# Differential attention in an encoder block on eight cores: maps combined in one vector operation, squares summed in a free part of a score bank, four key buffers, one DMA transpose per 128x4096 map

### What does this kernel compute?

```python
def diff_attention(q, k, v, lam):        # 6 heads, 2 maps of head dim 128 per head, values 256 wide
    def one_block(qblk):
        sc = jnp.einsum('bqhcd,bkhcd->bhcqk', qblk, k).astype(jnp.float32) * scale
        p = jax.nn.softmax(sc, axis=-1)
        a = (p[:, :, 0] - lam * p[:, :, 1]).astype(v.dtype)
        return jnp.einsum('bhqk,bkhe->bqhe', a, v)

def reference(...):
    h = rmsnorm(x, g_mix)
    z = h @ w_in                                   # q | k | v | fourier | gate_a | gate_f
    ...
    o = diff_attention(partial_rope(q), partial_rope(k), v, lam)
    o = rmsnorm(o, g_subln) * (1.0 - LAMBDA_INIT)  # over the 256 value columns, eps 1e-5
    merged = sigmoid(gate_a) * (o @ w_attn_branch) + sigmoid(gate_f) * (fourier_mix(f) @ w_four_branch)
    x = x + merged @ w_out
    x = x + (silu(h2 @ w_gate) * (h2 @ w_up)) @ w_down      # h2 = rmsnorm(x, g_ffn)
    return rmsnorm(x, g_final)
```

### What was edited?

- The two weighted maps were combined as `p1/s1 + p2*(c/s2)` in one multiplication of p2 (two halves) and one multiply-add (two halves). Now it is one multiply-add per half, `p1 + p2*(c*s1/s2)`, and the row scale 1/s1 is left out: the norm over the value columns cancels it, but for eps.
- So that eps is right, `dg` = diag(256 eps s1^2) is built on VectorE for each map (128x128), and a third matmul with ones adds it to the sum of squares.
- The sum of squares goes to bank 2 (the last third of a score bank, which the 1024-wide part leaves free), at step 8 of the item instead of inside the first gate projection. The score matmuls of step 10 wait for its logarithm.
- The second copy of the output (`copy_out(i - 1, 1)`) stands between the two halves of the item's last combining, instead of behind both.
- Four key buffers instead of three, values in two halves with transposes of their own, two gate weight buffers instead of four, one transpose per 128x4096 map instead of two of 128x2048.
- Gate work ends at slot 9 instead of 10 in items with two gates, and the three-gate items are 8 instead of 9; the work banks simply alternate.

```diff
@@ -668,104 +668,70 @@
 
     n_items = 24
     want = [6] + [2] * 23
-    for i in range(9):
-        want[1 + (i * 23) // 9] += 1
+    for x in range(8):
+        want[1 + (x * 23) // 8] += 1
     rest = 64 - sum(want)
     gate = 0
-    side = 0
+    slots = [[[] for _ in range(24)] for _ in range(n_items + 1)]
     uses = []
-    slots = [[[] for _ in range(24)] for _ in range(n_items + 1)]
...
     def spread(i, lo, hi, atoms):
         for x, atom in enumerate(atoms):
             slots[i][lo + x * (hi - lo) // len(atoms)].append(atom)
 
...
     for i in range(n_items + 1):
...
+        lead = 24 if i == 0 else 9 if count == 2 else 10
+        outs = list(range(gate, gate + count))
+        gate += count
+        uses += [('g', o) for o in outs]
+        spread(i, 0, lead, [('g', o, k) for o in outs for k in range(16)])
+        if i > 0:
+            uses += [('v', i - 1, 0), ('v', i - 1, 1)]
+            spread(i, lead, 24, [('v', i - 1, x // 32, x % 32) for x in range(64)])
+    bank = {key: x % 2 for x, key in enumerate(uses)}
+    before = {key: uses[x - 2] if x >= 2 else None for x, key in enumerate(uses)}
+    return slots, bank, before
 
 
 def attention_stage(g):
     nc, sig, dsig, pb = g.nc, g.sig, g.dsig, g.pb
-    slots, gate_bank, ss_bank, val_bank, before = attention_plan()
+    slots, side, before = attention_plan()
     s_ = Space(nc, "c_", 0, 212832)
-    kT = [s_.take(f"k{i}", [128, S_FULL], BF16) for i in range(3)]
-    vh = s_.take("v", [128, 32, 256], BF16)
+    kT = [s_.take(f"k{i}", [128, S_FULL], BF16) for i in range(4)]
+    vh = [s_.take(f"v{j}", [128, 32, 128], BF16) for j in range(2)]
     qh = [s_.take(f"q{i}", [128, 2, 512], BF16) for i in range(2)]
     p1 = [s_.take(f"pa{i}", [128, S_FULL], BF16) for i in range(3)]
     p2 = s_.take("pb", [128, S_FULL], BF16)
     aT = [s_.take(f"at{i}", [128, 32, 512], BF16) for i in range(2)]
     h1 = s_.take("h1", [128, 16, 2, 512], BF16)
-    gw = [s_.take(f"gw{i}", [128, 16, 128], BF16) for i in range(4)]
+    gw = [s_.take(f"gw{i}", [128, 16, 128], BF16) for i in range(2)]
     go = [s_.take(f"go{i}", [128, 512], F32) for i in range(2)]
     oo = s_.take("oo", [128, 2, 512], F32)
     sq = s_.take("sq", [128, 2, 512], BF16)
     rstd = s_.take("rstd", [128, 512], F32)
     on = s_.take("on", [128, 2, 512], BF16)
     ones = s_.take("ones", [128, 128], BF16)
+    dg = [s_.take(f"dg{i}", [128, 4, 128], BF16) for i in range(3)]
+    eye = s_.take("eye", [128, 128], F32)
     sums = [s_.take(f"sm{i}", [128, 2, 4], F32) for i in range(2)]
     small = [s_.take(f"ss{i}", [128, 8], F32) for i in range(2)]
...
     score_bank = [g.ps[:, 0:3, :].rearrange("p a b -> p (a b)"), g.ps[:, 3:6, :].rearrange("p a b -> p (a b)")]
     wb = [pb[6], pb[7]]
-
...
+    ssb = pb[2]
+    SS_SLOT = 8
+
...
     N = 24
     G = 4 * N
@@ -803,8 +770,6 @@
         old = before[key]
         if old[0] == 'g':
             return gcopied.when(old[1])
...
@@ -818,13 +783,15 @@
             i, qt = n // 4, n % 4
             mm = 2 * (i // 4) + c
             if part == 0:
-                w.wait_ge(*k_in[mm % 3].when(mm))
+                w.wait_ge(*k_in[mm % 4].when(mm))
                 w.wait_ge(*q_in[i % 2].when(i))
             if T >= 2:
                 w.wait_ge(*exped.when(T - 2))
+            if T >= 48 and T % 24 == SS_SLOT + 2:
+                w.wait_ge(*inv.when('ln', T // 24 - 2))
             lo, hi = PART[part]
             for x in range(lo, hi, 512):
-                ins = e.matmul(score_bank[T % 2][:, x - lo:x - lo + 512], lhsT=qh[i % 2][:, c, qt * 128:(qt + 1) * 128], rhs=kT[mm % 3][:, x:x + 512], start=True, stop=True)
+                ins = e.matmul(score_bank[T % 2][:, x - lo:x - lo + 512], lhsT=qh[i % 2][:, c, qt * 128:(qt + 1) * 128], rhs=kT[mm % 4][:, x:x + 512], start=True, stop=True)
             ins.then_inc(*scored.mark(T))
 
         def atom(a):
@@ -833,52 +800,61 @@
                 m, j = o // 2, o % 2
                 if k == 0:
                     w.wait_ge(*h1_in.end())
-                    w.wait_ge(*gw_in[m % 4].when(m))
+                    w.wait_ge(*gw_in[m % 2].when(m))
                     if before[('g', o)] is not None:
                         w.wait_ge(*bank_free(('g', o)))
-                ins = e.matmul(wb[gate_bank[o]][:], lhsT=gw[m % 4][:, k, :], rhs=h1[:, k, j, :], start=k == 0, stop=k == 15, skip_group_check=True)
+                ins = e.matmul(wb[side[('g', o)]][:], lhsT=gw[m % 2][:, k, :], rhs=h1[:, k, j, :], start=k == 0, stop=k == 15, skip_group_check=True)
                 if k == 15:
                     ins.then_inc(*gated.mark(o))
-            elif a[0] == 'v':
+            else:
                 i, j, kt = a[1], a[2], a[3]
                 if kt == 0:
-                    w.wait_ge(*v_in.when(i // 4))
+                    w.wait_ge(*v_in[j].when(i // 4))
+                    w.wait_ge(*bank_free(('v', i, j)))
+                if j == 0 and kt == 0:
                     for qt in range(4):
                         w.wait_ge(*tr[(4 * i + qt) % 3].when(4 * i + qt))
-                    w.wait_ge(*bank_free(('v', i, j)))
-                ins = e.matmul(wb[val_bank[i][j]][:], lhsT=vh[:, kt, j * 128:(j + 1) * 128], rhs=aT[i % 2][:, kt, :], start=kt == 0, stop=kt == 31, skip_group_check=True)
+                ins = e.matmul(wb[side[('v', i, j)]][:], lhsT=vh[j][:, kt, :], rhs=aT[i % 2][:, kt, :], start=kt == 0, stop=kt == 31, skip_group_check=True)
                 if kt == 31:
                     ins.then_inc(*valued.mark(i, j))
-            else:
-                i = a[1]
-                bank = wb[ss_bank[i]]
-                w.wait_ge(*sqd.when(i))
-                w.wait_ge(*bank_free(('s', i)))
-                e.matmul(bank[:], lhsT=ones[:], rhs=sq[:, 0, :], start=True, stop=False, skip_group_check=True)
-                e.matmul(bank[:], lhsT=ones[:], rhs=sq[:, 1, :], start=False, stop=True, skip_group_check=True).then_inc(*ss_mm.mark(i))
+
+        def sum_squares(i):
+            w.wait_ge(*sqd.when(i))
+            w.wait_ge(*diag.when(4 * i + 3))
+            e.matmul(ssb[:], lhsT=ones[:], rhs=sq[:, 0, :], start=True, stop=False, skip_group_check=True)
+            e.matmul(ssb[:], lhsT=ones[:], rhs=sq[:, 1, :], start=False, stop=False, skip_group_check=True)
+            e.matmul(ssb[:], lhsT=ones[:], rhs=dg[i % 3][:].rearrange("p a b -> p (a b)"), start=False, stop=True, skip_group_check=True).then_inc(*ss_mm.mark(i))
 
         w.wait_ge(*c_set.when('ones'))
         score(0)
         for T in range(T_ALL):
             if T + 1 < T_ALL:
                 score(T + 1)
+            if T + 1 >= 48 and (T + 1) % 24 == SS_SLOT:
+                sum_squares((T + 1) // 24 - 2)
             for a in slots[T // 24][T % 24]:
                 atom(a)
+        w.wait_ge(*exped.end())
         for s in range(24):
+            if s == SS_SLOT:
+                sum_squares(N - 2)
             for a in slots[N][s]:
                 atom(a)
-        atom(('s', N - 1))
+        w.wait_ge(*inv.when('ln', N - 2))
+        sum_squares(N - 1)
 
 
     def act(e, w):
         for s in g.stage_a_done:
             w.wait_ge(*s.end())
 
-        def invert(i):
+        def log_of_sum(i):
             w.wait_ge(*ss_mm.when(i))
             if i > 0:
                 w.wait_ge(*normed.when(i - 1))
-            e.activation(out=rstd[:], in_=wb[ss_bank[i]][:], func=AF.Ln, scale=1.0 / 256.0, bias=epsb[:, 0:1]).then_inc(*inv.mark('ln', i))
+            e.activation(out=rstd[:], in_=ssb[:], func=AF.Ln, scale=1.0 / 256.0).then_inc(*inv.mark('ln', i))
+
+        def rstd_of_log(i):
             w.wait_ge(*inv.when('ln', i))
             e.activation(out=rstd[:], in_=rstd[:], func=AF.Exp, scale=-0.5).then_inc(*inv.mark('exp', i))
 
@@ -893,17 +869,20 @@
                 if n >= 3:
                     w.wait_ge(*tr[n % 3].when(n - 3))
                 if n >= 2:
-                    w.wait_ge(*ratio.when('c', n - 2))
+                    w.wait_ge(*diag.when(n - 2))
             if c == 1 and part < 2 and n >= 1:
                 w.wait_ge(*mixed.when(n - 1, part))
             if c == 1 and part == 0 and n == 0:
                 w.wait_ge(*c_set.when('lam'))
             dst = p1[n % 3] if c == 0 else p2
             e.activation(out=dst[:, lo:hi], in_=score_bank[T % 2][:, 0:hi - lo], func=AF.Exp, scale=scale, accum_out=sums[n % 2][:, c, part:part + 1]).then_inc(*exped.mark(T))
-            if T // 24 >= 2 and T % 24 == 3:
-                invert(T // 24 - 2)
-        invert(N - 2)
-        invert(N - 1)
+            if T >= 48 and T % 24 == SS_SLOT:
+                log_of_sum(T // 24 - 2)
+            if T >= 48 and T % 24 == SS_SLOT + 1:
+                rstd_of_log(T // 24 - 2)
+        for i in range(N - 2, N):
+            log_of_sum(i)
+            rstd_of_log(i)
 
 
     def dve(e, w):
@@ -912,34 +891,36 @@
 
         def mix(n):
             sm, sl = sums[n % 2], small[n % 2]
+            i, qt = n // 4, n % 4
```

(108 more changed lines are left out.)

1 line of the change is left out of this document (removed).

### What did one profiled run look like?

How to read it: one execution, slowest core, us unless ns; L and a number is a source line. 1 busy time by engine, 2 the same in 40 slices (tenths; PEclk the granted TensorE clock), 3 DMA queues, 4 the chain that set the end, 5 groups by cost and what they waited for, 6 DMA issues and landing times.

```text
span 4928.7 us, 57571 instructions; the slowest of 8 cores (4874.5 to 4928.7 us)
## 1 busy us (share of the span) xinstructions
PE 4330.6 (88%) x18880; PEld 1882.8 (38%) x18880; DVE 2622.6 (53%) x3902; ACT 1412.5 (29%) x2082; POOL 318.0 (6%) x556
## 2 busy tenths in 40 slices
PE   3679988888688888888885799899999999999997
PEld 1234433333333333333332344344444444444443
DVE  3577446576365555555651454566664227776212
ACT  2211223221276666666751111111110011111000
POOL 0000000000000000000000000000000000000000
PEclk9889999999897878887898899999999999999999
DMA  8785357786577686776843758955555667776445
GB/s 183 175 193 111 88 135 168 180 187 134 145 150 137 131 150 122 151 136 117 152 101 115 209 155 205 248 95 89 86 86 115 158 158 124 132 134 104 92 99 135
DMA packets 686497, 688.03 MB, mean 140 GB/s; under 512 B 476032, under 2 KB 516992, under 8 KB 683648
## 3 DMA queue, kind: packets, MB, share of 16 engines
q1 hardware_dynamic: 613632, 424.27, 33.5%
q0 software_dynamic: 72576, 260.08, 31.9%
HBM read 717.78 MB, written 113.25 MB: 169 GB/s over the span
## 4 chain that ended last, share of the span: by engine, by line
PE 70%; DVE 10%; issue 6%; DMA 6%; ACT 4%; SPq 3%; POOL 0%; DVEq 0%; ACTq 0%; POOLq 0%
PE ps L1409 22%; PE ps L309 15%; PE ps L1431 12%; PE ps L849 4%; PE ps L827 4%; PE ps L1372 3%; PE ps L1385 3%; DVE c_pa L930 3%; PE ps L839 3%; ACT c_pb L902 2%; DMA b_x<-xT 2%; PE ps L327 1%; PE ps L1377 1%; PE ps L1147 1%; DVE c_pb L926 1%
## 5 line engine op out<-in xcount | busy, mean ns | idle before, releaser
L1409 PE MATMUL ps<-e_h,e_c 128*128 128x512 bf16 x3520 | 774.1, 379 | 0.0
L309 PE MATMUL ps<-b_h,b_c 128*128 128x512 bf16 x3040 | 698.0, 388 | 47.9 <-ACT b_tx L396 39.6
L1431 PE MATMUL ps<-e_a,e_w 128*128 128x512 bf16 x2816 | 608.1, 379 | 0.0
L827 PE MATMUL ps<-c_k,c_q 128*128 128x512 bf16 x1536 | 490.3, 427 | 54.3 <-DMA c_q<-q_scr 23.8
L1409 PEld LDWEIGHTS ps<-e_h,e_c 128*128 128x128 bf16 x3520 | 344.5, 98 | 415.6 <-issue 0.5
L309 PEld LDWEIGHTS ps<-b_h,b_c 128*128 128x128 bf16 x3040 | 302.0, 100 | 429.2 <-issue 88.5
L930 DVE SCALAR_TENSOR_TENSOR c_pa<-c_pa,c_ss,c_pb 128x2048 bf16<-128x2048 bf16 x192 | 442.4, 2346 | 0.0
L849 PE MATMUL ps<-c_at,c_v 128*128 128x512 bf16 x1536 | 424.1, 409 | 13.6 <-DMA c_v<-vT_scr 7.0
L902 ACT ACTIVATE c_pb<-ps 128x1536 bf16<-128x1536 f32 (+1 forms) x288 | 375.6, 1306 | 204.9 <-PE ps L827 145.4
L902 ACT ACTIVATE c_pa<-ps 128x1536 bf16<-128x1536 f32 (+1 forms) x288 | 375.8, 1307 | 151.1 <-PE ps L827 124.8
L1431 PEld LDWEIGHTS ps<-e_a,e_w 128*128 128x128 bf16 x2816 | 275.5, 98 | 332.3
(11 more groups left out here) (143 smaller groups left out, 3904.1 us busy)
## 6 DMA issues: line engine op xcount, KB each, us to landing
e_w<-w_gu POOLq DMA_DIRECT2D x176, 512.0 KB, 7.3
b_w<-w_z POOLq DMA_DIRECT2D x136, 512.0 KB, 8.8
b_x<-xT SPq DMA_DIRECT2D x128, 512.0 KB, 7.5
e_w<-w_dn POOLq DMA_DIRECT2D x64, 512.0 KB, 7.4
c_gw<-w_z POOLq DMA_DIRECT2D x32, 512.0 KB, 7.3
e_w<-w_o POOLq DMA_DIRECT2D x32, 512.0 KB, 7.8
e_x<-xT SPq DMA_DIRECT2D x64, 256.0 KB, 7.9
x_scr<-e_x SPq DMA_DIRECT2D x64, 256.0 KB, 7.5
```

The costliest lines, as they stand in the source:

```text
L309: ins = e.matmul(pb[use % 6][:], lhsT=lhs(k), rhs=hop[HOP[P]][:, c, k, :], start=first and k == 0, stop=k == 7, skip_group_check=True)
L827: ins = e.matmul(score_bank[T % 2][:, x - lo:x - lo + 512], lhsT=qh[i % 2][:, c, qt * 128:(qt + 1) * 128], rhs=kT[mm % 3][:, x:x + 512], s ...
L1409: ins = e.matmul(bank((hf, ff, b))[:], lhsT=lhs[:, k, :], rhs=h_ops[:, c, k, :], start=first and k == 0, stop=k == 7, skip_group_check=True)
L1431: ins = e.matmul(bank(('d', hf, dc, j))[:], lhsT=wslot(key)[:, ff % 16, :], rhs=aT[:, ff, j * 512:(j + 1) * 512], start=ff == 0, stop=ff = ...
```

### How long did it take before?

| what | value |
|---|---|
| measured time, median of 3 (lowest to highest) | 4942.49 us (4919.55 to 5280.88) |
| profiled execution, its own time / span | 4930.27 us / 4928.7 us |
| TensorE busy over the span | 4330.6 us (88%) |
| attention, first score matmul to last value matmul | 1326.5 to 2585.4 us |
| mean granted TensorE clock, slowest core | 0.932 |
| transpose of a 128x2048 half map, issue to landing, min / median / max | 4.3 / 4.5 / 10.6 us |
| VectorE copy of a work bank (512 columns) | 0.69 us |

### Faster or slower?

New time over old: 0.9604, so faster.

The changed kernel takes 0.9604 of the time of the kernel before, with a 95% interval of 0.949 to 0.9718: 195 us of some 4930.

A forecast was written before the change was run, and what follows sets the result against it. It took TensorE to set the pace in attention, busy about 217 of 250 us. Gains of 118 and 40 us less 31 us of costs made about 127 us: 4930 - 127 = 4803, predicted as 4805, between 4710 and 4920 us.

The forecast's parts named there:

- the wait for the squares: In attention, TensorE's 88.1 us of waits for the squares, behind VectorE's copy of the second output half, should go completely.
- the later place: Squares in attention are wanted at step 8 instead of step 1 or 2, some 9 us later.
- half of the gate matmuls' wait for copies: About half of TensorE's 46.4 us of waits for VectorE's copy that frees a work bank goes, counted as 23 us.
- the multiplication taken out of the combining: On VectorE, two 0.75 us operations fewer per pair of maps; off TensorE's path, but copies come 1.5 us or more sooner.
- The term itself: ScalarE's 59.1 us of waits for the combined map shrink, taking 7 of the 22.7 us that scores wait for exponentials.
- a transpose starting with the second half, and the late logarithm: Whole-map transpose moving twice as much, and step 10 awaiting the logarithm: a cost of about 1 us an item, 25 together.
- The strongest way to the other side: Full transpose lands after the next item's slot 9; TensorE waits 6 to 7 us in 24 items, ending near 4960 us.
- The clock term of 40 us: Matmuls run at half clock for some microseconds behind a wait; 23 long waits fewer in attention add 40 us of gain.
- its sentence of near 220 us for a clock of 0.95: If TensorE's low granted clock in attention, 0.80 to 0.83, rises to 0.95, the gain is near 220 us.

### Why was the prediction right in direction and range, and which terms were mis-sized?

The prediction was 4805 us against 4930 before (0.975), with a range of 4710 to 4920; the measured ratio is 0.9604, and the executions behind it took 4712.64 to 4753.97 us. The gain is 195 us where 127 were forecast.

**The main cause of the gain: in attention TensorE no longer waits for hand-overs from VectorE.** The stage, from the first score matmul to the last value matmul, fell from 1231 to 1019 us in the median of the eight cores; TensorE's idle time in it fell from 217 to 85 us and its busy time from 1014 to 930. The idle time is the larger part, 131 us. The busy time fell by 84 us, as the granted clock was higher, and only a part of that follows from the waits (see the clock below). All waits below are totals of the stage, medians of the eight cores where no core is named.

**That the wait for the squares would go completely: right.** It fell from 96 to 2 us. It is the largest single part, shown from both sides: moving the sum of squares alone in the kernel before, from inside the first gate projection to step 8, shortened the stage by 101 us and brought the kernel to 0.9843; putting it back from step 8 to step 2 in the changed kernel lengthened the stage by 87 us, to 0.9773. The prediction put the later place at 9 us; six steps of 1.8 to 2.2 us are 11 to 13 us, which changes nothing in the sum.

**That half of the gate matmuls' wait for copies would go, 23 us: too little, and for the wrong reason.** It went from 48 to 5 us. The prediction put it down to the shorter combining. In fact the third gate projection of an item used the work bank of the second and had to wait for its copy at once (nine of core 3's 13 waits, 4 to 5 us each). Letting the work banks alternate, with the sum of squares already moved and the long combining unchanged, took these waits from 48.4 to 2.2 us and the stage from 1130 to 1080 us.

**That the multiplication taken out of the combining was itself off TensorE's path: wrong for the changed kernel.** With the combining in two operations again, all else as changed, the stage was 47 us longer (1019 to 1066). ScalarE then waited 105 us for the map buffer, in place of 27, and the scores 56 us for ScalarE, in place of 16. The term itself, 7 us of shorter waits by way of ScalarE, came out: the scores' wait fell from 30 us to 22. But that row of the kernel before does not price the operation. Why it doesn't is not shown; with the sum moved and the banks in turn, and the long combining kept, the scores still waited only 29 us.

**That a transpose starting with the second half, and the late logarithm, would cost about 1 us an item, 25 us in all: right in kind, mis-sized.** TensorE waited 40 us for transposed maps (35 to 50), and never for the logarithm. Away from the changes of head these waits are 12 to 17 us, 0.5 to 0.7 us an item. The other 22 to 33 us come at the changes of head, where the maps share the queue with the transposes of the next head's values: one such wait was 9.77 us. With two transposes per map the whole was 30 us (22 to 45). The strongest way to the other side, 6 to 7 us in each of 24 items, had the right place and would have needed three to four times what was measured.

**Waits that the sum left out.** Those for keys (13 us), for values (5) and of value matmuls for copies (7) are all but gone too. With them the idle time adds up: 94 for the squares, 43 for the gate copies, 8 for the scores and 25 for these, less 40 for the transposed maps, are 130 us, where the prediction's terms make 93 (118 - 25).

**The clock term of 40 us: near for what it named, and too small for the whole.** It was counted as half-clock matmuls behind 23 long waits. With the sum put back to step 2 in the changed kernel 22 such waits returned, TensorE's time at half clock rose from 75 to 142 us, and its busy time rose by 32 us. The part behind waits is visible there: after a wait of 4.53 us for the sum the matmuls started 0.43 us apart. The Trainium skill ("TensorE: Matmul & The Clock Gate", "Part 1: The HAM clock gate (the "warmup" mystery)") describes a cold engine at 1.2 GHz, with starts 426.7 ns apart for 512 columns, and a warm one with 215.7; by that, this trace agrees. But the kernel before has long stretches that are neither, with nothing waiting in them (core 3: start, duration, group; then the window of 1795 to 1799 us, whose granted clock is 0.81):

```profile
1795.83 0.96 PE L839 MATMUL ps<-c_h,c_gw 128*128 128x512 bf16 x3
1796.62 0.96 PE L827 MATMUL ps<-c_k,c_q 128*128 128x512 bf16 x3
1797.41 0.96 PE L839 MATMUL ps<-c_h,c_gw 128*128 128x512 bf16 x3
...
1795.00:1799.00 4.00, 4.00 (x17) 1.65 (x16) 3.98 (x4) 2.40 (x5) 0.00 (x0) 0.81 1.13 143
```

Three matmuls here take 0.79 us, 0.263 each. In the changed kernel, again on core 3, they take 0.65, at a granted clock of 1.00:

```profile
1872.22 0.81 PE L794 MATMUL ps<-c_k,c_q 128*128 128x512 bf16 x3
1872.87 0.81 PE L806 MATMUL ps<-c_h,c_gw 128*128 128x512 bf16 x3
...
1870.00:1875.00 5.00, 5.00 (x25) 2.25 (x23) 5.00 (x4) 4.67 (x9) 2.44 (x1) 1.00 0.95 147
```

These stretches are not a property of the kernel before. In its profiled execution cores 2 and 3 ran at 0.81 for 563 and 580 us of attention and cores 0 and 1 never; in the changed kernel's, cores 0 and 1 did for 127 and 122 us. What brings them is not shown. So core 3, with 137 us less busy time and a clock from 0.84 to 0.96, overstates what the change did for the clock. Cores without any such stretch, 0 and 1 before and 2 to 7 after, went from 1217 to 1012 us: 146 us less idle, 55 us less busy. The prediction had read its low clock of 0.80 to 0.83 off core 2, one of the two that were most at 0.81, so its sentence of near 220 us for a clock of 0.95 rests on that core.

A slower clock also costs less than its busy time shows. In the kernel before, cores 2 and 3 were busy for 85 us more than cores 0 and 1, but idle for 45 us less, and their stage was 40 us longer.

**What else holds the gain.** Once the waits for VectorE were gone, TensorE reached the head changes before the loads: in the kernel before with the sum moved and the banks in turn it waited 29.3 us for keys and 53.8 us for values, and in the changed kernel none and 0.7. With three key buffers in the changed kernel 27.5 us for keys came back. So the early loads carry part of the gain though the kernel before waited 7.7 and 4.1 us for them (core 3). No run took the value loads alone, so their share in time isn't separated.

### What carries over to other kernels?

A wait in the profile of before is not the price of its cause: other waits hide it, and grow when they are taken away. Ask of each engine what the next limit is once the longest wait is gone; here waits for keys, values and ScalarE of 13, 5 and 30 us went up to 28, 54 and 56 us in kernels with only a part of the change. Look in the plan for hand-overs that only the order of the buffers makes: two work banks taking turns shortened the stage by 50 us, half as much as moving the sum of squares, though on another chip. That was run with the sum already moved; whether it gives as much with the sum in its old place is open. And compare several cores before a difference in clock is put down to a change: here cores of one execution differed by as much as 0.84 and 0.92.

### What did the hardware show that was not expected?

GpSimd's squaring of 128x512 numbers took three times as long when it ran beside VectorE's combining. In the changed kernel the output's second half is copied between the two halves of the combining, so that its squares run during the second (start, duration):

```profile
1707.57 0.68 DVE L923 COPY c_oo<-ps 128x512 f32<-128x512 f32 x1
1708.16 2.34 DVE L906 SCALAR_TENSOR_TENSOR c_pa<-c_pb,c_ss,c_pa 128x2048 bf16<-128x2048 bf16 x1
...
1708.39 3.01 POOL L986 TENSOR_TENSOR c_sq<-c_oo 128x512 bf16<-128x512 f32 x1 [12.10 <-DVE c_oo L923]
```

It took 3.01 us; in the kernel before no square took more than 1.04 us. The mean of the squares of both halves rose from 1035 to 1951 to 1980 ns in every kernel with that order, and stayed at 1035 ns in the two other kernels that copy behind the combining. The Trainium skill ("GPSIMD Engine Reference", "1. Specifications") names contention for SBUF with VectorE instructions that have two SBUF inputs, as this one has; the trace agrees. It costs TensorE hardly anything with the sum at step 8: it waited 2.2 us for squares in all.

On core 3 a transpose of a whole 128x4096 map landed 7.7 us after its issue in the median (6.7 at the least), one of a half map after 4.6 us (4.3 at the least).
